# Interleaving one output tile's products with the samples' thin value products

**Trace summary.** The page is one execution under the profiler, slowest core; times in us unless marked ns, Lnnn a source line. Parts: engine busy times, 40 slices in busy tenths (PEclk is TensorE's granted clock), DMA queues, the critical chain, the costliest instruction groups (busy, mean ns, idle before and its releaser), DMA issues. The chain is left out here.

```text
span 797.1 us, 16215 instructions
## 1 busy us (share of the span) xinstructions
PE 760.2 (95%) x6264; PEld 727.7 (91%) x6264; DVE 593.8 (75%) x1170; ACT 395.1 (50%) x850; POOL 125.3 (16%) x179
## 2 busy tenths in 40 slices
PE   6999998897999997899999999999999999999996
PEld 6999887874899997888899999999999999999996
DVE  5778674687467699666478899888888869876664
ACT  5523776422265333665344356555555558433344
POOL 0376303230004731000046000000000000000000
PEclk9999999999999999999999999999999999999999
DMA  9423333462597558895243214333333333334303
GB/s 269 114 54 87 102 107 145 146 214 104 169 307 239 180 171 254 276 360 175 79 122 107 74 42 122 109 103 104 104 102 105 106 90 108 111 106 121 103 16 108
DMA packets 141777, 109.96 MB, mean 138 GB/s; under 512 B 9733, under 2 KB 133726, under 8 KB 138621
## 3 DMA queue, kind: packets, MB, share of 16 engines
q1 hardware_dynamic: 134830, 90.65, 37.5%
q0 software_dynamic: 3104, 14.68, 5.6%
q10 hardware_dynamic: 3767, 3.59, 1.3%
HBM read 103.93 MB, written 5.20 MB: 137 GB/s over the span
## 5 line engine op out<-in xcount | busy, mean ns | idle before, releaser
L1968 DVE TENSOR_TENSOR wlo<-wraw,whi 128x512 fp32r<-128x512 f32 (+1 forms) x178 | 129.8, 765 | 44.5 <-ACT whi L1271 34.7
L2906 PE MATMUL ps<-B_hi,whi 128*128 128x260 f32 x384 | 110.6, 288 | 2.4 <-DVE B_lo L1969 1.2
L2908 PE MATMUL ps<-B_hi,wlo 128*128 128x260 f32 x384 | 108.9, 284 | 0.0
L2907 PE MATMUL ps<-B_lo,whi 128*128 128x260 f32 x384 | 108.9, 283 | 0.0
L1271 ACT ACTIVATE whi<-wraw 128x512 fp32r<-128x512 f32 (+1 forms) x138 | 78.6, 616 | 53.9 <-DMA wraw<-in_w_mv_dram 10.7
L2906 PE MATMUL ps<-A_hi,whi 128*128 128x260 f32 x264 | 76.6, 290 | 0.3 <-ACT kn_lo L1365 0.3
L2906 PEld LDWEIGHTS ps<-B_hi,whi 128*128 128x128 f32 x384 | 72.8, 190 | 3.3 <-issue 1.5
L2907 PE MATMUL ps<-A_lo,whi 128*128 128x260 f32 x264 | 75.2, 285 | 0.0
L2908 PE MATMUL ps<-A_hi,wlo 128*128 128x260 f32 x264 | 75.1, 284 | 0.0
L2907 PEld LDWEIGHTS ps<-B_lo,whi 128*128 128x128 f32 x384 | 72.9, 190 | 0.0
L2908 PEld LDWEIGHTS ps<-B_hi,wlo 128*128 128x128 f32 x384 | 72.8, 190 | 0.0
(11 more groups left out here) (560 smaller groups left out, 2388.9 us busy)
## 6 DMA issues: line engine op xcount, KB each, us to landing
kv_slot<-in_cache_mem_k_dram SPq DMA_DIRECT2D x8, 1024.0 KB, 8.9
kv_slot<-in_cache_mem_v_dram SPq DMA_DIRECT2D x8, 1024.0 KB, 8.1
wraw<-in_w_out_dram SPq DMA_DIRECT2D x14, 512.0 KB, 4.3
wraw<-in_w_up_dram SPq DMA_DIRECT2D x12, 512.0 KB, 4.4
xraw<-in_w_gate_dram SPq DMA_DIRECT2D x20, 256.0 KB, 3.6
xraw<-in_w_up_dram SPq DMA_DIRECT2D x10, 512.0 KB, 4.1
wraw<-in_w_in_dram SPq DMA_DIRECT2D x9, 512.0 KB, 4.2
wraw<-in_w_gate_dram SPq DMA_DIRECT2D x18, 256.0 KB, 4.3
```

The costliest lines, as they stand in the source:

```text
L1968: return dve.tensor_tensor(dst, src, high.bitcast(F32), ALU.subtract)
L2906: pe.matmul(dst, left[0], right[0], start=first, stop=False)
L2907: pe.matmul(dst, left[0], right[1], start=False, stop=False)
L2908: return pe.matmul(dst, left[1], right[0], start=False, stop=last)
```

**Starting point.**

- median of 3 runs: 797.6 us
- lowest, highest: 796.23 us, 799.01 us
- span of the profiled execution, first to last instruction: 797.1 us
- PE busy: 760.2 us, 95% of the span
- PE weight loads busy: 727.7 us, 91%
- DVE busy: 593.8 us, 75%
- ACT busy: 395.1 us, 50%
- mean granted TensorE clock: 0.994

**Computes.**

```python
def mixer_out(o_lat, pool_y, w_uv, w_out):
    B, T = o_lat.shape[:2]
    o_mla = jnp.einsum('bthr,rhv->bthv', o_lat, w_uv).reshape(B, T, MLA_WIDTH)
    return jnp.concatenate([o_mla, pool_y], -1) @ w_out
...
xp = xp + mixer_out(o_lat, py, w_uv[l], w_out[l])      # prompt, 512 rows
xs = xs + mixer_out(o_lat, sy, w_uv[l], w_out[l])      # samples, 8 rows
```

**Patch.** PE now waits for slot S_OUT (output tile 6) before the thin products, does half of tile 6's first half (12 thick matmuls), and then alternates: 6 thin matmuls of one head, 3 thick ones of tile 6, and so on. Tile 6 with f = 0 is so finished just behind the last thin product. ACT and DVE make the split of S_OUT before that of `("ot",)`. The bank of tile 6 is taken before that of `("uvs",)`.

```diff
-    o += [("o", 4, 0), ("o", 5, 0), ("ot",), ("uvs",)]
+    o += [("o", 4, 0), ("o", 5, 0), ("ot",), ("o", OUT_ORDER[0], 0), ("uvs",)]
     for n, m in enumerate(OUT_ORDER):
-        o += [("o", m, f) for f in (0, 1) if f or m >= NFIRST]
+        o += [("o", m, f) for f in (0, 1) if f or m >= NFIRST and n]
...
+            split_w(S_OUT)
             high(("ot",), ols_hi[:, :, :, :], full(act, ("ot",))[:, 0:2 * SQ].rearrange("p (r b h) -> p r h b", r=2, b=NB))
-            split_w(S_OUT)
             high(("uvs",), A_hi[:, 0:NH, TP:T], full(act, ("uvs",))[:, 0:NH * NB].rearrange("p (h b) -> p h b", h=NH))
...
             value(("rows",), dve.tensor_scalar(o_rows[:, :], accO[:, 0:KVL], srow[:, 11:12], None, ALU.mult))
+            split_w(S_OUT)
             low(("ot",), ols_lo[:, :, :, :], full(dve, ("ot",))[:, 0:2 * SQ].rearrange("p (r b h) -> p r h b", r=2, b=NB),
                 ols_hi[:, :, :, :])
             add_residual(("o", 5, 0), ("xo1", 5, 0), 5, 0)
-            split_w(S_OUT)
             low(("uvs",), A_lo[:, 0:NH, TP:T], full(dve, ("uvs",))[:, 0:NH * NB].rearrange("p (h b) -> p h b", h=NH),
...
+            m6 = OUT_ORDER[0]
+            b6 = out(("o", m6, 0))
+            def next_first(k0, k1):
+                for k in range(k0, k1):
+                    ins = mm3(b6[:, 0:TH], w(S_OUT, k), (A_hi[:, k, 0:TH], A_lo[:, k, 0:TH]), k == 0, k == KD - 1)
+                return ins
+            b = out(("uvs",))
+            def sample_values(h):
+                for r in (0, 1):
+                    ins = mm3(b[:, h * NB:(h + 1) * NB], w(S_UVS, r, h * P), (ols_hi[:, r, h, :], ols_lo[:, r, h, :]), r == 0, r == 1)
+                return ins
+            weights(S_OUT)
+            next_first(0, 4)
             split(("ot",))
             weights(S_UVS)
-            b = out(("uvs",))
             for h in range(NH):
-                for r in (0, 1):
-                    ins = mm3(b[:, h * NB:(h + 1) * NB], w(S_UVS, r, h * P), (ols_hi[:, r, h, :], ols_lo[:, r, h, :]), r == 0, r == 1)
+                ins = sample_values(h)
+                if h < NH - 1:
+                    next_first(4 + h, 5 + h)
             filled(ins, ("uvs",))
+            filled(next_first(KD - 1, KD), ("o", m6, 0))
```

More of the change, by code:

```diff
@@ L3317, in _ @@
                 for f, (c0, c1) in enumerate(HALF):
-                    if f or m >= NFIRST:
+                    if f or m >= NFIRST and n:
                         if f and n == 0:
```

**Effect.** New time over old: 1.0029, so close to no change.

The changed kernel takes 799.78 us (median of 22 runs, 797.96 to 801.93) against 797.27 for the kernel before in the same comparison: a ratio of 1.0029, 95% interval 1.002 to 1.0039, that is 2.3 us more. The forecast was 798.4 within 796.5 to 800.5, slower by 0.8. The way and the place were right; the loss is three times as large, at the edge of the 0.3% that can be told.

A forecast was written before the change was run, and what follows sets the result against it. The weight chain from S_OUT+3's split, not PE, bounds the stretch: 2.6 us later issue less 1.8 slack adds 0.8 to 797.6, giving 798.4 us, range 796.5 to 800.5; PE's 1.1 us lead is spent waiting.

The forecast's parts named there:

- What bounds the stretch: Around 200 to 250 us: the start of S_OUT+3's split, at 218.76, sets the time; PE being earlier alone gains nothing.
- Wait for S_OUT: Before tile 6's first matmuls, near 207.7: PE waits about 0.1 us for slot S_OUT's split weights.
- thin products ending: On PE: the thin matmuls end at 213.06 instead of 210.47, 2.59 us later.
- S_OUT+3 issued: On SP: the load goes out at 215.2 instead of 212.64, waiting for S_OUT+1's split, queued behind the thin result.
- the wait behind the thin result: Before tile 6's second half: PE waits about 0.3 us for A_lo, with only three thick matmuls to cover it.
- the slack that the load had: S_OUT+3 had landed at 216.9, before its split at 218.76: 1.8 us of slack, leaving 0.8 of 2.6 us lateness.
- the chain above: From S_OUT+3's split through S_OUT+5, S_OUT+6 and S_XQ to PE's wait at 248.37: everything 0.8 us later.
- The chain from there to tile 5: S_OUT+5's split at 225.5 leads to S_OUT+6's split done at 233.0, with PE waiting there 2 us instead of 0.
- PE setting the time: Rival: if S_OUT+3 lands by about 218.4, or the chain has slack, PE's 1.1 us come through: 796.5 us; chance 0.15.
- The late load: Rival: S_OUT+3, crowded by close-following transfers, takes 6.6 us and is split at 221.8: +3.1, 800.7 us; chance 0.12.
- The third: Rival: most executions before have no clock fall here, or it falls in the mixture: 2.3 us lost, 799.9 us; chance 0.19.
- The rule on idle gaps: At the gapless thin run: by this rule nothing needs repair, so the mixture gains PE 0 instead of 1.54 us.

The follow-up runs named there:

- the last version: Changed kernel with split of S_OUT+1 and load of S_OUT+3 moved ahead, and both memory-row loads behind S_OUT+4: 798.87 us, ratio 1.0018.

**Why the prediction was right, and what was mis-sized.**

*What bounds the stretch* was read rightly: PE is 1.0 us ahead at tile 6's second half, its clock held, and nothing of that reached the end. The run with the split of S_OUT+1 first, in which only one split changes place on ACT and DVE, takes the loss away (1.0029 and 1.0037 become 0.9999, with intervals that do not meet); the run with the late load alone brings most of it back without touching PE's list. That the queue behind the thin result makes the loss is so shown, not argued. How the lateness runs on from there to the end of the program is read from profiles, and in part stays open (below).

*The terms.* Wait for S_OUT about 0.1; thin products ending 213.2 for 213.06; S_OUT+3 issued at 215.4 for 215.2, landing in 4.2 for 4.3, split from 219.55 for 219.5; S_OUT+5 issued at 221.5, which is what 225.5 less 4.0 makes. All hold; the wait behind the thin result was 0.17 us for 0.3.

*The step that failed* is the one behind: "Of the 2.6 us, 1.8 are taken up by the slack that the load had. The rest, 0.8 us, goes down the chain above: S_OUT+5 at 225.5". The term that was mis-sized is the load of S_OUT+5. The sum gave it the 4.0 us from issue to landing that it had taken before, and it took 6.1. SP issues S_OUT+3, memory rows, S_OUT+4, memory rows, then S_OUT+5, all into one queue. In the kernel before the second memory rows went out here:

```profile
215.83 0.58 SPq L1035 DMA_DIRECT2D m_nat<-in_mem_prompt_dram  x1
```

With 6.6 us to landing the group of four was in at about 222.5, and S_OUT+5 landed 2.2 us behind it, at 224.7. In the changed kernel the group was in at 217.04 + 8.2 = 225.2, 226.2 in common time, so 225.5 would have put S_OUT+5 ahead of its group; it landed 1.4 us behind it. These are the nine profiles in which all four loads stand behind SP's wait for the thin result, in common time:

| | S_OUT+3 issued | last of the four in | S_OUT+5 issued | S_OUT+5 in | tile 5's second half |
|---|---|---|---|---|---|
| before | 212.6 | 222.5 | 220.7 | 224.7 | 232.2 |
| changed | 215.4 | 226.2 | 221.5 | 227.6 | 236.5 |
| changed, again | 215.6 | 225.6 | 221.8 | 227.8 | 235.3 |
| split of S_OUT+1 first | 214.3 | 223.8 | 220.4 | 225.4 | 232.9 |
| split order alone | 212.9 | 222.8 | 221.0 | 224.8 | 232.3 |
| one thin run | 214.1 | 224.1 | 220.0 | 225.5 | 233.0 |
| late load alone | 216.8 | 225.5 | 222.6 | 227.2 | 234.7 |
| rows behind S_OUT+4 | 215.6 | 225.3 | 221.8 | 226.7 | 234.2 |
| keys later | 215.3 | 226.5 | 221.2 | 227.9 | 235.4 |

In every row S_OUT+5 lands 1.4 to 2.3 us behind the last of the four. So the slack belonged to one load and not to the stream that it heads; the load behind has to be priced from the landing of the whole group. How much of a late start is handed on differs: 2.7 us made 2.9 in the changed kernel and 3.0 made 3.1 in its repeat, but 1.7 made 0.7 with the split first and 4.2 made 2.5 with the late load alone. The group took 10.8 and 9.9 us in the first two and 9.4 and 8.7 in the other two. SP issues the memory rows more slowly in the first two (last section); that this is the cause was not tested, and no run took a load out of the group and left the rest as it was.

The chain from there to tile 5 was right. It is 7.4 us from the split of S_OUT+5 to the last low part of S_OUT+6 (224.73 to 232.15 before), and in 13 of the 14 profiles PE starts tile 5's second half 7.4 to 7.5 us after that split. The other one is the changed kernel's first: S_OUT+6 was issued only at 226.8, once S_OUT+4, late itself, was split, and took 7.7 us.

A second term was missing: the new wait on PE mostly came together with a fall of the clock. It came with that wait or within 1.6 us behind it in the changed kernel, in its repeat, in the run with the keys moved, in the one with the rows behind and in the one with a single thin run (waits of 2.2 to 3.7 us); in two others (the rows first, 2.3 us, and the last version, 1.9 us) it did not come there. Where it comes, some 15 matmuls at 1.2 GHz cost about what the earlier trace rows had shown at the other place, an estimate of 1.5 us. So the changed kernel moved that loss, rather than saved it.

Not all of the lateness reaches the end. With the n-th matmul of a profile set beside the n-th of the kernel before, in common time, PE in the changed kernel is 4.3 us late at tile 5, 5.6 behind the slowed matmuls, 4.2 from 248 to 290 us, where the old wait of 1.2 us is gone, and 2.7 from 335 us to the end. In the repeat these are 3.1, 4.6, 3.2 and 1.1 to 1.4. The medians show 2.3 to 3.0 in all. Between 290 and 335 us each profile has falls of the clock at places of its own (before at 326.5, changed at 311.2 and 328.3 in common time); how much they give or take there was not settled.

That the time fell inside the range is in part luck. The loss was nearly three times the forecast's, and the range reached that far for the sake of rivals that did not come about.

*The rivals.* PE setting the time is out for the changed kernel. (Its "no such load took under 3.8 us" holds for the rows shown; the shortest of the 61 weight loads of 512 KB in that trace took 3.5, still above the 3.2 that this rival needs.) The late load had about the right size (3 us from crowding, for 2.3) and the wrong slot: S_OUT+3 was not crowded, those behind it were. The third, that the fall is not there in every execution, has the sum nearest to the measured time, 799.9, but gets no support: with the thin run where it was before, all four profiles (the kernel before, the split order alone, the early split and load on it, the late load alone) have a fall between 209.9 and 211.7 us in common time. With the mixture three of eight profiles still have one, near 213 to 214, and the thin products are not late in them; with one run behind 12 thick matmuls neither of two. So in these few profiles it is rarer with the mixture, and not excluded.

*The rule on idle gaps* (the Trainium skill, "TensorE: Matmul & The Clock Gate", section "Why this matters for your kernels") puts such drops down to idle gaps of PE between bursts of matmuls. Of the seven new waits of 1.9 to 3.7 us, five had a fall with them or close behind and two had none; the fall behind the thin run, which has no gap, does not agree with it. So the rule alone tells neither where the clock falls here nor where it holds.

**What to carry to other kernels.**

When work is delayed, look at what stands behind it on the other engines' queues and can go ahead: here moving one split by one place undid the loss as far as it can be measured. Slack read for one transfer is not slack of the queue it stands in: follow the group to the landing of its last load, and price what lands next from there, not only from its own issue and the time that it took before. And a new wait on PE may have to be priced with the matmuls behind it at half clock, as in five of seven profiles here.

**What was not expected of the hardware.**

SP's issue of the first memory rows took 1.70, 1.68 and 1.51 us in the changed kernel, its repeat and the run with the keys moved, against 0.58 or 0.59 before, with the split first and with the late load alone. With one thin run it took 1.09, and the second memory rows in the last version 2.88. In the changed kernel it holds back S_OUT+4 by about a us. It is not DVE's work beside it alone: in the run with the split first DVE is splitting too, and the issue takes 0.58. What lengthens it was not found.

Putting the memory rows ahead of S_OUT+3, into time in which the DMA engines were idle (share 0.01 from 212.5 to 214.4 us in the changed kernel's profile), made the kernel 1.0 to 1.7 us slower by the ratios, not faster. S_OUT+3 then took 6.5 us behind them, not 4.2; but S_OUT+5 landed when it did in the changed kernel, and tile 5's second half started no later (235.2 in common time), so where the time was lost was not found.
